# Block 1's RMS-norm roots multiplied into the projections' accumulators instead of into their input

### What is the reference?

```python
def rms_norm(x, g):
    y = x * lax.rsqrt(jnp.mean(x * x, axis=-1, keepdims=True) + EPS)
    return y * g

for l in range(2):                       # block 1, x is (512, 1024)
    h = rms_norm(x, attn_norm_g[l])
    proj = h @ w_in[l]                   # 1024 -> 3584: q/k with head norms, values, a Silu gate
    ...                                  # retention and differential attention
    x = x + concat(ret, da) @ w_out[l]
    h = rms_norm(x, ffn_norm_g[l])
    x = x + (silu(h @ w_gate[l]) * (h @ w_up[l])) @ w_down[l]   # 1024 -> 2816 -> 1024
# block 2: the same shapes with 512 + 256 positions, shift and scale from a condition vector,
# neighbourhood attention, then sliding-window attention with rotary q and k
```

### What was edited?

In block 1 the input tiles of the projections are now only `x * gain`, so that they don't wait for the root. The inverse root is spread into a tile `rb` and multiplied in when the accumulator is read. ACT makes the high part straight from `xT` and DVE all eight low parts; POOL has none there. TensorE's sums over features and the spreading stand inside the next unit pair, whose second unit now comes after all of the first. At the program's start the matrices and most small constants are loaded behind x, the first weights beside it, and the squares are summed on DVE. In the gated part DVE takes the gate's accumulator times `rb`, ACT applies Silu in SBUF, and DVE multiplies by `rb` a second time, before the product with the other accumulator. The projections `w_in` that ACT copied out are now taken by DVE. Two smaller edits: ahead of the sliding-window layer the first two unit pairs of q's weights are asked for before the rotary tables' load waits for the norm, and the spreading of k's head norms comes later in the next units. The norm counters of block 2 are renumbered to suit.

```diff
                             sp.wait_ge(w_lo_ready, i * 2 + (u0 + par - 1))
+                        elif par:
+                            sp.wait_ge(x_in[1], 16)
                         sp.dma_start(w_raw[par][:, 0:ph["K"] * P].rearrange("p (a n) -> p a n", a=1),
...
                 if roped(ph):
-                    sp.wait_ge(n_xn_ready, KT * ph["norm0"])
+                    weights(dict(ph, pairs=(0, 2)))
+                    sp.wait_ge(n_xn_ready, KT * (ph["norm0"] - 2 * DEPTH))
                     sp.dma_start(s_cos[:], d["rope"][0]).then_inc(tab["rope"], 16)
                     sp.dma_start(s_sin[:], d["rope"][1]).then_inc(tab["rope"], 16)
                     sp.dma_start(s_band[:], d["band"]).then_inc(tab["swa"], 16)
                 if "weight" in ph:
-                    weights(ph)
+                    weights(dict(ph, pairs=(2, 4)) if roped(ph) else ph)
                     if ph["kind"] == "proj" and ph["weight"] == "na_qkv":
...
                 u0, K = ph["unit0"], ph["K"]
-                hidden = K == FH
+                hidden, late = K == FH, ph["fresh"] and ph["fresh"]["kind"] == "late"
                 hi, lo = (h_hi, h_lo) if not hidden else (b_hi, b_lo) if u0 < MOD_UNITS else (a_hi, a_lo)
                 segs = segments(ph["T"], CTX_AT if hidden else S)
-                for par, k in LATE_LAST if hidden else alternate(6 if ph["T"] == S else 3):
+                order = LATE_LAST if hidden else alternate(KT if late else 6 if ph["T"] == S else 3)
+                for step, (par, k) in enumerate(order):
                     if k == 0:
...
                         last.then_inc(mm_done, 1)
+                    if late and step == (9 if first else 3):
+                        pack_norm(ph["fresh"])
+                    if late and step == (13 if first else 10):
+                        spread_norm(ph["fresh"])
 
...
                         head_sums(ph, n // 2 - 1)
-                    if k == 5:
+                    if k == (KT + 2 if ph["T"] == T2 and n == 2 else 5):
                         head_casts(ph, n // 2 - 1)
                 ends[0] = tail
 
-            def norm(ph):
+            def pack_norm(ph):
 
                 n0, T = ph["norm0"], ph["T"]
-
                 if n0 == 0:
-                    for k in range(KT):
-                        pe.wait_ge(n_sq_ready, k + 1)
-                        for mm in pack_chunks(n_sq[k % 2], T, k == 0, k == KT - 1):
-                            mm.then_inc(n_sum, 1)
-                else:
-                    pe.wait_ge(n_added, (KT - 1) * n0)
-                    pack_chunks(n_sum_sq, T, True, False)
-                    pe.wait_ge(n_sq_ready, KT * n0 + KT - 1)
-                    pack_chunks(n_sq[0], T, False, False)
-                    pe.wait_ge(n_sq_ready, KT * n0 + KT)
-                    for mm in pack_chunks(n_sq[1], T, False, True):
-                        mm.then_inc(n_sum, 1)
-                pe.wait_ge(n_recip, n0 + 1)
-                spread_chunks(T)
+                    pe.wait_ge(mats_in, 16)
+                pe.wait_ge(n_added, (KT - 1) * (n0 + 1))
+                pack_chunks(n_sum_sq, T, True, False)
+                pe.wait_ge(n_sq_ready, KT * n0 + KT - 1)
+                pack_chunks(n_sq[0], T, False, False)
+                pe.wait_ge(n_sq_ready, KT * n0 + KT)
+                for mm in pack_chunks(n_sq[1], T, False, True):
+                    mm.then_inc(n_sum, 1)
+
+            def spread_norm(ph):
+                pe.wait_ge(n_recip, ph["norm0"] + 1)
+                spread_chunks(ph["T"])
 
...
                 act.dma_start(xT[:, 2 * q:2 * q + 2, 0:S], d["x"][:, 2 * q:2 * q + 2, :]).then_inc(x_in[q], 16)
-                if q == 0:
-                    act.dma_start(mats[:], d["mats"]).then_inc(mats_in, 16)
-            act.dma_start(small[:], d["small"]).then_inc(constants_in, 16)
+            act.dma_start(mats[:], d["mats"]).then_inc(mats_in, 16)
+            act.dma_start(small[:, GAINS:], d["small"][:, GAINS:]).then_inc(constants_in, 16)
 
...
 
+            def hi_late(ph, k):
+
+                gain = col("g_" + ph["which"], KT * ph["layer"] + k)
+                act.activation(h_hi[:, k, 0:S], xT[:, k, 0:S], ACT.Copy, scale=gain).then_inc(h_hi_ready, 1)
+
+            def root(ph):
+                act.wait_ge(n_sum, ph["chunk0"] + len(chunks(ph["T"])))
+                act.activation(n_rs[:], n_packed, ACT.Sqrt, bias=eps1[:]).then_inc(n_std, 1)
+
+            def late_end(ph, split):
+
+                n0 = ph["norm0"]
+                hi_late(ph, 0)
+                act.wait_ge(acc_free, ph["unit0"])
+                act.wait_ge(n_added, (KT - 1) * (n0 + 1))
+                act.activation(n_sq[1][:, 0:S], xT[:, KT - 1, 0:S], ACT.Square).then_inc(n_sq_ready, 1)
+                hi_late(ph, 1)
+                hi_late(ph, 2)
+                split(1)
+                for k in range(3, KT):
+                    hi_late(ph, k)
+                root(ph)
+
+            def beginning(ph):
+
+                act.wait_ge(gains_in, 16)
+                for q in range(4):
+                    act.wait_ge(x_in[q], 16)
+                    hi_late(ph, 2 * q)
+                    hi_late(ph, 2 * q + 1)
+                    if q in (0, 2):
+                        hi_part(q // 2, 16, KT)
+                act.dma_start(lam_vec[:], d["lam"]).then_inc(loaded, 16)
+                act.dma_start(silu_c[:], d["c"]).then_inc(loaded, 16)
+                act.activation(stats[:, 20:21], eps1[:], ACT.Sqrt).then_inc(table_in, 1)
+                for k in range(KT):
+                    if k >= 2:
+                        act.wait_ge(n_added, k)
+                    act.activation(n_sq[k % 2][:, 0:S], xT[:, k, 0:S], ACT.Square).then_inc(n_sq_ready, 1)
+                root(ph)
+
             def resid(ph):
...
 
+                late = T is not None and ph["unit0"] < MOD_UNITS and ph["unit0"] + KT < MOD_UNITS
+
                 def body(i, split):
                     for par in range(2):
                         act.wait_ge(mm_done, i * 2 + (ph["unit0"] + par + 1))
+                        if late and isinstance(i, int) and i * 2 + par == KT - 1:
+                            late_end(phases[phases.index(ph) + 1], split)
+                            continue
                         split(par)
                         if T is not None:
                             act.wait_ge(acc_free, i * 2 + (ph["unit0"] + par + 1))
                             if not (isinstance(i, int) and i == 0):
-                                act.wait_ge(n_added, i * 2 + ((KT - 1) * (n0 - 1) + par))
+                                act.wait_ge(n_added, i * 2 + ((KT - 1) * n0 + par))
                             act.activation(row(n_sq[par][:, 0:T]), xT[:, bass.ds(i * 2 + par, 1), 0:T],
                                            ACT.Square).then_inc(n_sq_ready, 1)
-                units_of(ph, body, peel=0 if T is None else 1)
+                units_of(ph, body, peel=0 if T is None else KT // 2 if late else 1)
 
             def norm(ph):
                 n0, T = ph["norm0"], ph["T"]
-                if n0 == 0:
-                    act.activation(stats[:, 20:21], eps1[:], ACT.Sqrt).then_inc(table_in, 1)
-                    for k in range(KT):
-                        act.wait_ge(x_in[k // 2], 16)
-                        if k >= 2:
-                            act.wait_ge(n_sum, 8 * (k - 1))
-                        act.activation(n_sq[k % 2][:, 0:T], xT[:, k, 0:T], ACT.Square).then_inc(n_sq_ready, 1)
-                    act.dma_start(lam_vec[:], d["lam"]).then_inc(loaded, 16)
-                    act.dma_start(silu_c[:], d["c"]).then_inc(loaded, 16)
-                act.wait_ge(n_sum, 8 * (KT - 1) + ph["chunk0"] + len(chunks(T)))
-                act.activation(n_rs[:], n_packed, ACT.Sqrt, bias=eps1[:]).then_inc(n_std, 1)
-                if n0 == 0:
-                    for par in range(2):
-                        hi_part(par, 16, KT)
+                root(ph)
                 for k in range(KT):
-                    act.wait_ge(n_xn_ready, KT * n0 + k + 1)
-                    if ph["block"] == 1 or k in POOL_TILES["norm"]:
+                    act.wait_ge(n_xn_ready, KT * (n0 - 2 * DEPTH) + k + 1)
+                    if k in POOL_TILES["norm"]:
                         act.activation(h_hi[:, k, 0:T], n_xn[k % 4][:, 0:T], ACT.Copy).then_inc(h_hi_ready, 1)
...
                 def body(i, split):
+                    if ph["func"] == "silu" and i == 0:
+                        act.activation(stats[:, 23:24], eps1[:], ACT.Silu)
                     for par in range(2):
                         act.wait_ge(mm_done, i * 2 + (ph["unit0"] + par + 1))
-                        dst = proj1 if ph["T"] == S and ph["weight"] == "w_in" else proj
+                        dst = proj1 if ph["weight"] == "w_in" else proj
+                        if ph["weight"] == "w_in":
+                            split(par)
+                            if ph["func"] == "silu":
```

(118 more changed lines are left out.)

### What does the profiler show before the change?

One profiled execution on the slowest core, in us unless ns is written; L12 is line 12 of the kernel. 1 busy time (PEld: TensorE's weight loads), 2 busy tenths in 40 slices (PEclk: granted clock), 3 DMA queues, 4 the chain that ended last, 5 costly groups with the idle time before them and its releaser, 6 DMA issues.

```text
span 3067.4 us, 46468 instructions
## 1 busy us (share of the span) xinstructions
PE 2981.4 (97%) x16904; PEld 2398.4 (78%) x16904; DVE 1585.0 (52%) x2527; ACT 1144.6 (37%) x1735; POOL 1053.2 (34%) x458
## 2 busy tenths in 40 slices
PE   8999999999999999999999999999999899999999
PEld 6866788887857788877886687888888777878887
DVE  5357654556357544554315746541553348566372
ACT  4264441223274442232226733321332227543232
POOL 3433444443433444442220023332223240244443
PEclk9999999999999999999999999999999899999999
DMA  4421343433411344431111111121111110122222
GB/s 165 142 102 38 127 151 124 147 132 104 164 60 56 125 146 131 146 124 49 48 65 42 53 42 55 62 69 56 67 64 66 56 62 8 38 86 95 91 97 101
DMA packets 78029, 272.75 MB, mean 89 GB/s; under 512 B 8160, under 2 KB 15328, under 8 KB 77792
## 3 DMA queue, kind: packets, MB, share of 16 engines
q1 hardware_dynamic: 76256, 267.09, 26.2%
q10 hardware_dynamic: 1664, 4.18, 0.4%
HBM read 269.14 MB, written 2.10 MB: 88 GB/s over the span
## 4 chain that ended last, share of the span: by engine, by line
PE 58%; issue 26%; POOL 8%; DVE 5%; ACT 2%; POOLq 0%; DMA 0%; ACTq 0%; DVEq 0%
PE ps L663 43%; POOL w_lo L556 7%; PE ps L701 4%; PE ps L1085 1%; PE ps L772 1%; PE ps L1067 1%; PE ps L814 1%; DVE s_s L2081 1%; PE ps L928 1%; PE ps L917 1%; DVE s_s L2071 1%; PE ps L952 1%; PE ps L909 1%; DVE h_lo L1701 1%; PE ps L827 1%
## 5 line engine op out<-in xcount | busy, mean ns | idle before, releaser
L556 POOL TENSOR_TENSOR w_lo<-w_raw,w_hi 128x1024 fp32r<-128x1024 f32 (+1 forms) x364 | 945.0, 2596 | 1533.6 <-ACT w_hi L1178 1533.6
L663 PE MATMUL ps<-h_hi,w_hi 128*128 128x512 f32 (+1 forms) x2816 | 953.2, 372 | 8.2 <-POOL w_lo L556 4.2
L663 PE MATMUL ps<-h_hi,w_lo 128*128 128x512 f32 (+1 forms) x2816 | 945.1, 369 | 0.0
L663 PE MATMUL ps<-h_lo,w_hi 128*128 128x512 f32 (+1 forms) x2816 | 944.1, 368 | 0.0
L1178 ACT ACTIVATE w_hi<-w_raw 128x1024 fp32r<-128x1024 f32 (+1 forms) x364 | 406.4, 1116 | 1352.0 <-PE ps L663 1229.4
L663 PEld LDWEIGHTS ps<-h_hi,w_hi 128*128 128x128 f32 x2816 | 489.4, 188 | 116.2 <-issue 12.9
L663 PEld LDWEIGHTS ps<-h_hi,w_lo 128*128 128x128 f32 x2816 | 489.1, 188 | 90.8
L663 PEld LDWEIGHTS ps<-h_lo,w_hi 128*128 128x128 f32 x2816 | 488.4, 188 | 89.4 <-issue 0.7
L1855 DVE TENSOR_SCALAR conv_y<-u_pad,small 128x770 f32<-128x770 f32 (+1 forms) x88 | 176.3, 2004 | 192.2 <-ACT u_pad L1371 192.0
L1808 DVE SCALAR_TENSOR_TENSOR xT<-ps,mod,xT 128x512 f32 (+1 forms) x72 | 45.4, 659 | 306.7 <-PE ps L663 259.9
L1634 DVE CUSTOM_DVE_ANT_0 mod_junk<-mod_w,silu_c 128x1024 f32<-128x1024 f32 x96 | 139.3, 1451 | 123.5 <-DMA mod_w<-w_mod_dram 121.6
(11 more groups left out here) (213 smaller groups left out, 3708.4 us busy)
## 6 DMA issues: line engine op xcount, KB each, us to landing
mod_w<-w_mod_dram SPq DMA_DIRECT2D x96, 512.0 KB, 3.5
w_raw<-w_gu_dram SPq DMA_DIRECT2D x88, 512.0 KB, 3.4
w_raw<-w_down_dram SPq DMA_DIRECT2D x64, 704.0 KB, 4.1
w_raw<-w_up_dram SPq DMA_DIRECT2D x88, 512.0 KB, 3.4
w_raw<-w_in_dram SPq DMA_DIRECT2D x56, 512.0 KB, 3.5
w_raw<-na_qkv_dram SPq DMA_DIRECT2D x24, 512.0 KB, 3.4
w_raw<-w_out_dram SPq DMA_DIRECT2D x16, 512.0 KB, 3.5
n_bias<-rpb_dram SPq DMA_DIRECT2D x24, 256.0 KB, 3.1
```

The source lines that it names most:

```text
L556: pool.tensor_tensor(w_lo[par][:, 0:cols], w_raw[par][:, 0:cols], w_hi[par][:, 0:cols].bitcast(F32), ALU.subtract).then_inc(w_lo_ready, 1)
L663: last = pe.matmul(acc[par][:, to:to + n], w[par][:, k * P:k * P + P], r[:, k, frm:frm + n], start=begin, stop=end)
```

### How long did it take before?

| | before |
|---|---|
| measured time, median of 3 | 3068.52 us (3068.37 to 3069.59) |
| profiled execution, its own time | 3069.21 us |
| its span | 3067.4 us |
| TensorE busy | 2981.4 us (97%) |
| DVE / ACT / POOL busy | 1585.0 (52%) / 1144.6 (37%) / 1053.2 us (34%) |
| granted TensorE clock, mean | 0.989 |
| 0 to 20 us: PE busy | 8.23 us |
| 30 to 40 us: PE busy, granted clock | 7.74 us, 0.83 |
| 320 to 330 us (second norm): PE busy, clock | 6.13 us, 0.93 |
| 700 to 710 us (third norm): PE busy, clock | 7.57 us, 0.66 |
| 1000 to 1010 us (fourth norm): PE busy, clock | 6.14 us, 0.89 |
| 1010 to 1020 us: PE busy, clock | 9.73 us, 0.77 |

### What was expected?

TensorE was taken to bound the kernel, busy 2981.4 of 3067.4 us. From 3068.5 us, 13 for the norms, 4 for the start and 4.5 for block 2 were subtracted: 3047 us, range 3039 to 3056.

### Did it help?

About level: a run takes 0.2% less time than it did.

With the change the kernel takes 3063.68 us (median of 10 runs, 3058.18 to 3069.43) against 3068.44 us before (10 runs, 3062.54 to 3076.5) on the same chip. The ratio is 0.998, with a 95% interval of 0.9971 to 0.9989: faster by 4.8 us, where I had forecast 21.5. The profiled execution of the changed kernel took 3069.43 us, at the upper end of its runs, and its span equals that of before to 0.1 us. So the two traces, one execution of each kernel, are compared stretch by stretch, and not by their ends.

What follows compares the result with a forecast made beforehand.

Steps and rivals of the forecast that it cites:

- zero for the gated part: Gated part: DVE gets two more products of about 0.7 us a round but idles 4.28 of 10.9 us, so costs nothing.
- one way to a slower kernel: Gated part: GpSimd stretches DVE's products and modulation, a round takes 12.5 us, 44 rounds cost 70 us: 3117 us; slower 0.04.
- The norms: Second to fourth norms in block 1: TensorE begins the fresh pair sooner, gaining 4, 4.5 and 4.5 us, 13 in all.
- The start: Program start: first large matmul moves from 17.08 to about 10 us; 4 us of 7 kept.
- ACT's chain: At the start the third unit waits for ACT's squares, root and condition's Silu with two table loads; 4 of 7 us kept.
- q's weights: Block 2: weights in time remove most of a 3.6 us wait, later spreading one of 2.0 us: 4.5 us together.

### Why was the prediction wrong?

The direction held: faster, by 0.2% and not 0.7%. The time of 3063.68 us lies outside the range of 3039 to 3056.

**Main cause.** The whole measured gain comes from the two small edits in block 2, and the large part in block 1 costs a little. With the edits for q's weights and k's spreading alone the kernel took 3060.91 us, 0.9964 (0.9951 to 0.9977) of before; with block 1's part alone 3074.91 us, 1.0015 (1.0005 to 1.0025) of before. I had given the block 1 part 17 of 21.5 us. Its gain was paid back by weights that come late.

**Missed: the late weights, 10.1 us.** I had put the two further products of DVE in the gated part at nothing, since DVE sits idle 4.28 us in a round of 10.9. For the products that was right: they took 0.69 us each in all 44 rounds, and no round became DVE's. The step that failed is that zero for the gated part: I looked at DVE's load and not at what waits for DVE. The change also puts the modulation, two dot products that DVE computes for block 2 in each round, behind its first read of an accumulator. SyncE's load of the next modulation weights, mod_w, waits for these dot products, and the next weights stand behind it in the same queue. At the first entry to w_down the load of mod_w went out 4.2 us later, measured from the unit before, and the weights landed 3.0 us later. In the middle of the gated part there is slack for that, and a round takes 10.9 us as before. Where the larger w_down weights begin, and where the Silu phase begins, there is none: the first w_down unit took 12.35 us in place of 11.2, four times, and the first Silu units 7.21 and 9.13 in place of 5.44. With the modulation put back in front and the products kept, these six were exactly as before and the kernel took 3060.15 us, a ratio of 0.9963. It didn't give back all 10 us, as 4.2 us of new waits for accumulators came in. Putting mod_w's load ahead of one of a pair's two weight loads made it 3264.07 us, which shows how costly a weight load behind that wait can be.

I had named one way to a slower kernel, that GpSimd stretches DVE's new products and the modulation until DVE sets the pace of a round. The modulation was indeed stretched. In its new place the second dot product runs beside GpSimd's w_lo and took 3.29 us in place of 1.23 ahead of all six late stretches; over the kernel the two dot products took 401 us in place of 298. It didn't make the rounds longer, for which I had priced it, but it is 2.1 of the 4.2 us by which mod_w's load came late. No run takes the stretching away alone, so its share stays a reading of the traces.

**The norms: 5.8 us, not 13.** The idea was right, TensorE began the fresh pair, the first two weight units behind a norm, 0.9 us after the last residual unit instead of about 6. The pair's cost was mis-sized: I had it over 16 us after the residual units, and it took 19.1 at the second norm against 20.1 before. All eight low parts are now DVE's, and they meet GpSimd's w_lo for the pair's second unit: a low part of 0.75 us took 2.35, TensorE waited 1.7 us, and the granted clock fell to half, 1.2 GHz, for 3.4 us. With the rounding of those weights moved behind all high parts the stall moved along with w_lo and the three units took 24.61 us against 24.57. The Trainium skill, SBUF — State Buffer, in "Who interferes with whom", states that a DVE instruction with two SBUF inputs contends with a GpSimd instruction that reads SBUF. The traces agree: the low part reads xT and h_hi from SBUF and is held. And with the modulation put back in front, DVE's product of the gate tile and rb, both in SBUF, met w_lo in 40 rounds of 44 and took 1.5 to 2.6 us, while its product of an accumulator and rb, with one SBUF input, met it in 38 and stayed at 0.69. The second reason is the clock. At the fourth norm the kernel before had 6.8 us at half clock and the changed one none, and three units took 23.08 us in place of 26.37; the kernel with block 1's part alone, which has the same instructions there, had 3.4 us at half clock and took 24.55. Of the three norms that one gave 3.3 us, most of it clock, and the two others 1.6 and 1.0, where unchanged code moves by up to 0.8 between traces.

**The start: -1 us, not +4.** TensorE began at 10.97 us, near the 10 I had said, and ended its first unit 9.4 us sooner. The second unit gave back 7.0 us: it waits 2.6 us for the sum of squares, which ACT now begins after all high parts and one table load, and runs part of the way at half clock. The third gave back 2.3, and the fifth 1.1. I had named ACT's chain and priced it at 3 us; it took all. Moving DVE's setup out of the way turned a wait of 3.5 us for the accumulator into one of 4.1 us for the weights that ACT rounds at 29 us, and the time stayed (3064.8 us).

**q's weights: 8.4 us, not 4.5.** I took most of the two waits, 3.6 and 2.0 us, and left out the clock. It fell to half within the first wait, and TensorE then worked 5.4 us at half clock, worth 2.7 us. The sum 3.6 + 2.0 + 2.7 = 8.3 us is an estimate from these rows; the two units in which the waits stood became 8.4 us shorter, with the whole change and with these two edits alone (8.9 and 8.5 with the units around them).

### What carries over to other kernels?

Before moving work of one engine, list what waits for it, transfers included, and what stands behind those transfers in the same queue: an engine with 40% idle time can still sit in front of the weights. Look too at what the moved work runs beside in its new place: here a dot product of 1.23 us became one of 3.29. Price each phase's first round on its own, where slack of the steady rounds is gone. A wait of TensorE with a lower clock behind it is worth its own length and half of the time that TensorE then works at half clock, so small fixes of such waits may beat a large rearrangement that trades one idle stretch for several short ones.

### What did the runs show that I had not expected?

- 20 units of w_up in block 2 took 166.40 us in the trace before and in that of one experiment, and 169.60 us in the six others, steadily 0.16 us a unit (8.32 and 8.48), at full granted clock and with no wait shown. Both paces occur with the code of block 1 changed. One with block 1 as before (q's part alone) had the slower pace, so it doesn't follow block 1's change; what sets it wasn't tried.
- The late entries to w_down are all or nothing: 12.35 or 11.2 us, and nothing between. With the modulation behind the take, DVE's read of the accumulator, they were late 12 times of 16 in four kernels, with it in front 0 of 12 in three. The traces show what decides. The first w_lo of w_down and the second dot product of the modulation want to run at the same time, 3 us before the unit is due. In the 12 late cases the dot product began first and took 1.23 us; w_lo began 0.1 to 0.9 us behind it and took up to 4.2 us in place of 3.2, and ended at the same point each time. In the 4 others the weights had landed early enough for w_lo to begin 0.3 to 0.5 us ahead of the dot product; then w_lo was on time, and the dot product took 4.12 us.
- The first Silu unit of a layer was late by anything from 1.6 to 4.6 us in those four kernels. The three latest of the eight, 9.13, 9.32 and 10.08 us, are those with 3.4 us at half clock behind the wait. Three tables that the layer needs are loaded between mod_w and these weights, and came late with them.
